# Mixer convolution accumulated in two PSUM banks, gates on two banks, pooled means without the wide count table, 25 taps ahead of the gates

## What was changed

The accumulator of the 31-tap convolution moves from the SBUF tile `cacc` to PSUM banks 4 and 5, and the last tap writes `cacc`. The gate products use banks 0 and 1 in turn (before: 0 to 3), and the branch products banks 2 and 3 (before: 4 and 5). The output product and the transposes after it use other banks. The count table `invc` has 16 columns for each channel tile in place of 256; columns behind these are scaled by the constant 1/w with the subtraction in the same instruction. The GLU product goes straight into the convolution's input, with its last 96 columns made again for the state rows. 25 is the number up to which taps stand before the gates (taps 1 to 24), so that the six taps at the three places complete the convolution and none is left for the second eight gate tiles.

```diff
 N_OUT = D // CH
 KH = KT // 2
 ORDER = (0, 2, 3, 1)
-TAPS_EARLY = 17
+TAPS_EARLY = 25
 TAIL = 96
 RMS_EPS, LN_EPS = 1e-6, 1e-5
 LP = HP + NPR
...
     conv_rows = pa("conv_rows", [NB * HC // 2, 2, BW])
     sconv_rows = pa("sconv_rows", [NB * HS, BW])
     ws_rows = pa("ws_rows", [P, 4, P])
-    invc = pa("invc", [P, CT, NPR])
+    invc = pa("invc", [P, CT, HP + 1])
     pext = pa("pext", [P, CT, EP])
     prm = pa("prm", [P, CT, NPRM])
     wsT = pa("wsT", [P, 4, P])
...
     TURN_BANK = (1, 2)
 
 
-    NORM_BANK = (banks[0], banks[1], banks[2], banks[6], banks[0], banks[1])
+    NORM_BANK = (banks[4], banks[5], banks[6], banks[3], banks[4], banks[5])
+    OUT_BANK = (banks[4:7], banks[0:3])
+    conv_ps = banks[4:6]
 
     block = ctx.enter_context(nc.Block())
 
...
                         pattern=[[-1, P]], channel_multiplier=1).then_inc(const, 1)
 
         g.memset(before[:, :], 1.0).then_inc(const, 1)
-        g.iota(invc[:, :, :], pattern=[[0, CT], [1, NPR]], base=1, channel_multiplier=0,
+        g.iota(invc[:, :, :], pattern=[[0, CT], [1, HP + 1]], base=1, channel_multiplier=0,
                allow_small_or_imprecise_dtypes=True)
         pool.wait_ge(const, 4)
         g.affine_select(out=before[:, :], in_=before[:, :], compare_op=ALU.is_gt, fill=0.0, base=0,
...
         def tails():
 
             pe.wait_ge(sem("z_done"), 1)
+            pe.wait_ge(sem("glu_tail"), 1)
             pe.wait_ge(sem("ln_cent"), 2)
             pe.wait_ge(sem("ln_root"), 2)
             for x, k0 in enumerate((0, 2, 8)):
...
             g = i * 8 + j
             if j % 2 == 0:
                 pe.wait_ge(sem("lo_done"), i * 8 + (2 * (N_PROJ + j // 2) + 1))
-            if isinstance(i, int) and g < 4:
+            if isinstance(i, int) and g < 2:
                 pe.wait_ge(sem("pj_ev"), 13 + g)
             else:
-                pe.wait_ge(sem("gate_sg"), g - 3)
-            split_product(banks[j % 4][:, 0:T], q, 0, KT, cols,
+                pe.wait_ge(sem("gate_sg"), g - 1)
+            split_product(banks[j % 2][:, 0:T], q, 0, KT, cols,
                           lambda k: xh[:, k, :], lambda k: xl[:, k, :], 0,
                           i * 8 + (2 * (N_PROJ + j // 2) + 2) if j % 2 == 0 else None).then_inc(sem("gate_mm"), 1)
             pe.wait_ge(sem("br_ready"), i + 1)
-            if not (isinstance(i, int) and g < 2):
+            if isinstance(i, int) and g < 2:
+                pe.wait_ge(sem("pj_ev"), 15 + g)
+            else:
                 pe.wait_ge(sem("gp_done"), g - 1)
-            out = banks[4 + j % 2][:, 0:T]
+            out = banks[2 + j % 2][:, 0:T]
             split_product(out, q, KT, CT, cols, lambda k: brh[:, i * CT + k, :],
                           lambda k: brl[:, i * CT + k, :], 0).then_inc(sem("br_mm"), 1)
             if extra:
...
 
             q = c % 2
             t0, n = TILES[t]
-            out = banks[3 * q + t][0:n, 0:CH]
+            out = OUT_BANK[q][t][0:n, 0:CH]
+            if c == 0 and t == 2:
+                pe.wait_ge(sem("tail_done"), 2)
             if c >= 2:
                 pe.wait_ge(sem("wo_add"), NT * (c - 2) + t + 1)
             for k in range(k0, k1):
...
         out_tile(N_OUT - 1, 0)
         out_tile(N_OUT - 1, 1)
         pe.wait_ge(sem("wo_add"), NT * (N_OUT - 1))
-        pe.wait_ge(sem("tail_done"), 2)
         norm_rows(0)
         out_tile(N_OUT - 1, 2)
         norm_rows(1)
...
         norm_rows(2)
         logits(1)
         logits(2)
-        keep_clock(6, banks[5])
+        keep_clock(6, banks[2])
 
         pe.wait_ge(sem("both_done"), 1)
         pe.wait_ge(sem("count_w"), 1)
...
                 last = mm(banks[6][:, t * NE:(t + 1) * NE], (before_r if u == t else ones_r)[0:n, :], both[0:n, u, :],
                           start=(u == 0), stop=(u == t))
         last.then_inc(sem("cum_mm"), 1)
-        keep_clock(1, banks[5])
+        keep_clock(1, banks[2])
 
 
         def rows_in(i):
...
             act.wait_ge(sem("gate_mm"), g + 1)
             if not (isinstance(i, int) and g < 2):
                 act.wait_ge(sem("gp_done"), g - 1)
-            f(sig[j % 2][:, :], banks[j % 4][:, 0:T], ACT.Sigmoid).then_inc(sem("gate_sg"), 1)
+            f(sig[j % 2][:, :], banks[j % 2][:, 0:T], ACT.Sigmoid).then_inc(sem("gate_sg"), 1)
 
         def next_hi(i, j, kn=KT + CT):
 
...
         own.last()
         own.step(v.tensor_tensor(sum16[64:128, 15:], sum8[64:128, 15:], sum8[64:128, 7:-8], ALU.add))
         own.last()
+        early = HP + 1
         for n, (w, sums) in enumerate(zip(WINDOWS, (sum2[:, 0, :], sum4[:, 0, :], sum8, sum16))):
             q, ct = slice(64 * (n % 2), 64 * (n % 2) + 64), n // 2
-            v.tensor_tensor(vn[q, ct, 0:NPR], sums[q, HP:LP], invc[q, ct, :], ALU.mult)
-            last = v.tensor_scalar(smp(vn[q, ct:ct + 1, :])[:, 0], sums[q, LP:].rearrange("p (b s) -> p b s", b=NB)[:, :, HP:],
-                                   1.0 / w, None, ALU.mult)
+            v.scalar_tensor_tensor(vn[q, ct, early:NPR], sums[q, HP + early:LP], 1.0 / w, proj[q, ct, early:NPR],
+                                   ALU.mult, ALU.subtract)
+            v.scalar_tensor_tensor(smp(vn[q, ct:ct + 1, :])[:, 0],
+                                   sums[q, LP:].rearrange("p (b s) -> p b s", b=NB)[:, :, HP:], 1.0 / w,
+                                   smp(proj[q, ct:ct + 1, :])[:, 0], ALU.mult, ALU.subtract)
+            last = v.tensor_tensor(vn[q, ct, 0:early], sums[q, HP:HP + early], invc[q, ct, :], ALU.mult)
         own.step(last)
         own.last()
-        v.tensor_tensor(vn[:, :, :], vn[:, :, :], proj[:, 0:2, :], ALU.subtract).then_inc(sem("pool_ready"), 1)
+        v.tensor_tensor(vn[:, :, 0:early], vn[:, :, 0:early], proj[:, 0:2, 0:early], ALU.subtract).then_inc(sem("pool_ready"), 1)
 
 
         dve.wait_ge(sem("pj_ev"), 6)
         dve.wait_ge(sem("prep_done"), 2)
-        own.step(v.tensor_tensor(proj[:, 2:4, :], proj[:, 2:4, :], proj[:, 4:6, :], ALU.mult))
+        v.tensor_tensor(cext[:, :, HC:LC], proj[:, 2:4, 0:NPR], proj[:, 4:6, 0:NPR], ALU.mult)
+        own.step(v.tensor_tensor(seg(cext, LC, HC)[:, :, :, HC:], smp(proj[:, 2:4, :]), smp(proj[:, 4:6, :]), ALU.mult))
         own.last()
-        v.tensor_copy(cext[:, :, HC:LC], proj[:, 2:4, 0:NPR])
-        own.step(v.tensor_copy(seg(cext, LC, HC)[:, :, :, HC:], smp(proj[:, 2:4, :])))
-        own.last()
+        v.tensor_tensor(proj[:, 2:4, T - TAIL:T], proj[:, 2:4, T - TAIL:T], proj[:, 4:6, T - TAIL:T], ALU.mult).then_inc(sem("glu_tail"), 1)
         conv_parts = [(ct, part) for ct in range(CT) for part in range(2)]
 
         def tap_view(ext, base, hist, ct, part, k):
...
         def acc_view(acc, ct, part):
             return acc[:, ct, 0:NPR] if part == 0 else smp(acc[:, :, :])[:, ct]
 
+        def conv_view(ct, part):
+
+            if part == 0:
+                return conv_ps[ct][:, 0:NPR]
+            return conv_ps[ct][:, NPR:T].rearrange("p (b s) -> p b s", b=NB)
+
         conv = sem("conv_step")
         for ct, part in conv_parts:
-            v.tensor_scalar(acc_view(cacc, ct, part), tap_view(cext, LC, HC, ct, part, 0),
+            v.tensor_scalar(conv_view(ct, part), tap_view(cext, LC, HC, ct, part, 0),
                             prm[:, ct, PRM["dw"]:PRM["dw"] + 1], prm[:, ct, PRM["dwb"]:PRM["dwb"] + 1],
                             ALU.mult, ALU.add).then_inc(conv, 1)
 
...
 
             for n, (ct, part) in enumerate(conv_parts):
                 dve.wait_ge(conv, k * 4 + (n - 3))
-                acc = acc_view(cacc, ct, part)
-                v.scalar_tensor_tensor(acc, tap_view(cext, LC, HC, ct, part, k), prm[:, ct, bass.ds(k, 1)], acc,
+                acc = conv_view(ct, part)
+                out = acc_view(cacc, ct, part) if isinstance(k, int) and k == CW - 1 else acc
+                v.scalar_tensor_tensor(out, tap_view(cext, LC, HC, ct, part, k), prm[:, ct, bass.ds(k, 1)], acc,
                                        ALU.mult, ALU.add).then_inc(conv, 1)
 
         def br_low(n, val):
...
             dve.wait_ge(sem("br_mm"), g + 1)
             if not (isinstance(i, int) and g < 2):
                 dve.wait_ge(sem("mg_add"), g - 1)
-            v.tensor_tensor(prod[j % 2][:, :], sig[j % 2][:, :], banks[4 + j % 2][:, 0:T], ALU.mult).then_inc(sem("gp_done"), 1)
+            v.tensor_tensor(prod[j % 2][:, :], sig[j % 2][:, :], banks[2 + j % 2][:, 0:T], ALU.mult).then_inc(sem("gp_done"), 1)
             dve.wait_ge(sem("gp_done"), g + 1)
             if isinstance(i, int) and g == 0:
                 dve.wait_ge(sem("merged_zero"), 1)
...
             for t, (_, n) in enumerate(TILES):
                 dve.wait_ge(sem("wo_mm"), NT * c + t + 1)
                 xc = x_tok[0:n, t, c * CH:(c + 1) * CH]
-                v.tensor_tensor(xc, xc, banks[3 * (c % 2) + t][0:n, 0:CH], ALU.add).then_inc(sem("wo_add"), 1)
+                v.tensor_tensor(xc, xc, OUT_BANK[c % 2][t][0:n, 0:CH], ALU.add).then_inc(sem("wo_add"), 1)
```

## The computation

```python
proj = xn @ w_in                                  # split: pool, conf, sconv, sgu, gate
# a: windowed means (windows 2, 4, 8, 16, the count capped at the start) minus the row itself
means = (cs[end] - cs[end - w]) / minimum(pos + 1, w)
br_a = einsum(means - a, pool_w) * pool_scale
# b: GLU, causal depthwise convolution of width 31, layernorm, silu
glu = g_lin * sigmoid(g_gate)
cb = causal_dwconv(ext_b, conf_dw) + conf_dw_b    # 31 taps
br_b = silu(layernorm(cb))
# c: short convolution (3 taps);  d: chunked spatial mix of layernorm(v)
for i, br in enumerate((br_a, br_b, br_c, br_d)):
    merged += sigmoid(a_gate[i]) * (br @ w_branch[i])
out = merged @ w_out                              # then residual, rmsnorm, experts
```

## Baseline

| | before |
|---|---|
| median of 3 runs | 610.12 us (608.46 to 611.41) |
| profiled execution, its own time | 607.07 us |
| its span | 605.1 us |
| PE busy | 555.8 us (92%) |
| DVE busy | 309.8 us (51%) |
| ACT busy | 179.2 us (30%) |
| POOL busy | 173.8 us (29%) |

### One profiled run, no edit

One profiled execution on the slowest core, in us unless ns is written; L12 is line 12 of the kernel. 1 busy time (PEld: TensorE's weight loads), 2 busy tenths in 40 slices (PEclk: granted clock), 3 DMA queues, 4 the chain that ended last, 5 costly groups with the idle time before them and its releaser, 6 DMA issues.

```text
span 605.1 us, 8634 instructions
## 1 busy us (share of the span) xinstructions
PE 555.8 (92%) x3240; PEld 403.9 (67%) x3240; DVE 309.8 (51%) x503; ACT 179.2 (30%) x295; POOL 173.8 (29%) x87
## 2 busy tenths in 40 slices
PE   6989987499669999999889999999999999999992
PEld 4889986499659999999855537364553737364431
DVE  3999999869957454331672133214141332314316
ACT  6443434224216433453232211121211121121123
POOL 2855884435607667636030000000000000000002
PEclk8999997699969999999979999999999999999997
DMA  9852543404322534537295969799897979794902
GB/s 275 243 177 95 195 137 101 133 24 137 102 87 88 174 118 144 168 123 296 81 426 208 422 266 429 299 425 370 356 402 320 427 291 426 303 386 160 395 3 87
DMA packets 51634, 140.68 MB, mean 232 GB/s; under 512 B 3744, under 2 KB 38255, under 8 KB 39295
## 3 DMA queue, kind: packets, MB, share of 16 engines
q1 hardware_dynamic: 51287, 140.30, 61.0%
q10 hardware_dynamic: 320, 0.01, 0.0%
HBM read 138.54 MB, written 2.14 MB: 232 GB/s over the span
## 4 chain that ended last, share of the span: by engine, by line
PE 69%; DVE 19%; issue 7%; ACT 2%; DMA 1%; DVEq 1%; SPq 0%; ACTq 0%
PE bank L795 18%; PE bank L825 9%; PE bank L841 7%; PE bank L772 6%; PE bank L560 6%; PE bank L561 6%; PE bank L562 6%; DVE cacc L1334 5%; DVE merged L1363 2%; PE bank L696 2%; PE bank L866 1%; PE bank L697 1%; PE bank L698 1%; DVE invc L1258 1%; DMA g1b<-in_norm_g 1%
## 5 line engine op out<-in xcount | busy, mean ns | idle before, releaser
L464 POOL TENSOR_TENSOR wl<-raw,wh 128x1024 fp32r<-128x1024 f32 (+1 forms) x56 | 158.7, 2855 | 119.6 <-ACT wh L991 109.5
L560 PE MATMUL bank<-xh,wh 128*128 128x320 f32 x384 | 122.4, 319 | 0.8 <-POOL wl L464 0.8
L561 PE MATMUL bank<-xl,wh 128*128 128x320 f32 x384 | 119.8, 312 | 0.0
L562 PE MATMUL bank<-xh,wl 128*128 128x320 f32 x384 | 119.7, 312 | 0.0
L795 PE MATMUL bank<-wgu,xgT 128*64 128x512 f32 x512 | 112.8, 594 | 0.0
L506 POOL TENSOR_TENSOR x_tok<-x_tok,gfb 128x512 f32<-128x512 f32 (+1 forms) x2 | 3.3, 1656 | 288.4 <-ACT x_tok L1218 288.4
L795 PEld LDWEIGHTS bank<-wgu,xgT 128*64 128x64 f32 x512 | 36.1, 137 | 69.4 <-issue 68.5
L560 PEld LDWEIGHTS bank<-xh,wh 128*128 128x128 f32 x384 | 73.6, 192 | 2.7 <-POOL wl L464 1.1
L561 PEld LDWEIGHTS bank<-xl,wh 128*128 128x128 f32 x384 | 73.6, 192 | 0.6 <-issue 0.4
L562 PEld LDWEIGHTS bank<-xh,wl 128*128 128x128 f32 x384 | 73.3, 191 | 0.0
L1334 DVE SCALAR_TENSOR_TENSOR cacc<-cext,prm,cacc 128x256 f32<-128x256 f32 x120 | 71.5, 669 | 0.0
(11 more groups left out here) (233 smaller groups left out, 787.4 us busy)
## 6 DMA issues: line engine op xcount, KB each, us to landing
wgu<-in_w_gate SPq DMA_DIRECT2D x32, 1024.0 KB, 8.9
wgu<-in_w_up SPq DMA_DIRECT2D x32, 1024.0 KB, 11.0
wd<-in_w_down SPq DMA_DIRECT2D x32, 1024.0 KB, 11.3
raw<-in_w_in SPq DMA_DIRECT2D x23, 1024.0 KB, 5.3
raw<-in_w_branch SPq DMA_DIRECT2D x16, 256.0 KB, 5.5
raw<-in_w_out SPq DMA_DIRECT2D x4, 1024.0 KB, 4.9
x_tok<-in_x_prompt SPq DMA_DIRECT2D x2, 512.0 KB, 3.8
raw<-in_w_in SPq DMA_DIRECT2D x2, 512.0 KB, 8.3
```

The source lines that it names most:

```text
L464: g.tensor_tensor(wl[q][:, rows, :], raw[q][:, rows, :], wh[q][:, rows, :].bitcast(F32), ALU.subtract).then_inc(sem("lo_done"), 1)
L560: mm(out, w_h, mh(m0 + k), start=(k == 0), stop=False)
L561: mm(out, w_h, ml(m0 + k), start=False, stop=False)
L562: last = mm(out, w_l, mh(m0 + k), start=False, stop=(k == kn - 1))
```

## Expected

The prediction took TensorE to bound the kernel, with five mixer stops for VectorE, 26 us in all. Its terms, 8 (transposes) + 10.7 (merges, last tap) + 2 (clock), together 21 us, gave 589 us, range 581 to 597.

## Measured

Change in run time: -3.6%.

The changed kernel takes 587.77 us (median of 4 runs, 585.85 to 588.15) against 609.29 us for the kernel before in the same comparison (608.14 to 611.41). The medians lie 21.5 us apart; the ratio is 0.9637 with a 95% interval of 0.96 to 0.9673, so 3.6% faster. The forecast was 589 us, with 581 to 597 as the range.

What follows compares the result with a forecast made beforehand.

Steps and rivals of the forecast that it cites:

- Tap instructions of 0.31 us on a bank, 96 of them in 30 us from about 46 us, VectorE free near 77 us: Early convolution taps: with a PSUM accumulator they run as undisturbed ones do, leaving VectorE free before gate tile 0.
- Pooled means, a wait of 2.0 us removed: TensorE's stop for VectorE's pooled means in the mixer: the smaller count table removes its 2.0 us.
- The wait at the variance of v (5.2 us) removed: TensorE's stop for the square of the centred v: it goes, 5.2 us, since the centring no longer waits for taps.
- The transposes of the normalised v moved by 8 us, their wait staying at about 8 us: Merge 1 starts at about 88.5 us, not 96.58, so transposes move by 8 us, containing the means and variance terms.
- 10.7 us of waits for merges and the last tap removed: Second eight gate tiles: no taps stand there, so waits of 3.0 us (merges) and 7.7 us (last tap) go.
- 2 us of clock regained: TensorE's granted clock after the removed stops: about 2 us regained, estimated from the clock's low slices.
- Two gate banks cost nothing: Gate products on two banks: no cost while each sigmoid follows its product within one tile.

## Afterwards

### Why the prediction came out right, and where its steps missed

The main cause of the 21.5 us is that the convolution's accumulator lies in PSUM banks. A tap (one of the 31 steps of the convolution, four multiply-and-add instructions on VectorE) that has both inputs in SBUF is held up by GpSimd's subtraction beside it; with the accumulator in a bank it isn't. Before, VectorE's taps thus came to an end so late that TensorE waited for what VectorE does behind them. With the accumulator alone put back into SBUF, the changed kernel took 607.39 us, a ratio of 0.997 (0.994 to 1.0001) to the kernel before: no gain was left that the times can tell from none. In the kernel before, with GpSimd's subtractions for six projection chunks cut to a quarter, the 64 early tap instructions, still in SBUF, took 22.30 us in place of 43.5, and the kernel 600.65 us. Both sides of the mechanism are shown. The Trainium skill, "SBUF — State Buffer", section "Who interferes with whom", states the same rule: a VectorE instruction with two SBUF inputs contends with a GpSimd instruction that reads SBUF, and the port pair that they share is an exclusive lock. The traces agree: beside ten subtractions of GpSimd ten of 64 tap instructions with both inputs in SBUF took 2.5 to 3.6 us, while with one input in a bank none of 96 took over 0.49 us.

Point by point:

- **Tap instructions of 0.31 us on a bank, 96 of them in 30 us from about 46 us, VectorE free near 77 us:** the mechanism and the end were right, the start wasn't. They started at 49.22 us, took 28.1 us (0.29 each) and ended at 77.31 us, so two misses partly cancelled. The start came late because the last subtraction of the means and the smaller part of the GLU product, each with two inputs in SBUF, took 2.26 and 2.43 us beside GpSimd. VectorE then had 10 us to spare, so the later start cost nothing behind the taps.
- **Pooled means, a wait of 2.0 us removed:** wrong. The map product (TensorE's first product of the pooled means) started at 43.7 us in place of 42.4, and the wait became 3.9 us. Behind it, from 40 to 50 us, the granted clock was 0.83 in place of 1.00. The step took a smaller table for a shorter time. The four instructions that cap the counts took 6.80 us on 16 columns, against 7.07 us on 256, because GpSimd held them up; and the last subtraction, now of 32 columns and not 640, took 2.26 us beside GpSimd, not 0.83. With the old means put back the kernel took 588.18 us, no different from 587.77. The length of the wait is partly chance: in the changed kernel with the SBUF accumulator the same new subtraction took 0.19 us, and the wait was 1.7 us.
- **The wait at the variance of v (5.2 us) removed:** right, it went.
- **The transposes of the normalised v moved by 8 us, their wait staying at about 8 us:** too large. They moved by 5.3 us (115.0 to 109.7), with the wait at 8.1 us. The prediction let the merge of gate tile 1 (its product with the gate, added up) start at 88.5 us; it ran at 91.85 us, 3.35 us later. Of these about 1.7 us were lost in the prediction itself: TensorE in the kernel before was ready for the variance, which stands ahead of that merge, only at 89.9 us (its product started at 95.1 us after a wait of 5.2), and the merge came 0.35 us behind it in the changed kernel. The other 1.6 us are TensorE's: it came to the variance at 91.5 us, because the wait for the pooled means and the lower clock behind it had cost more than the 0.8 us gained at a wait for GpSimd's low halves, which was gone. The chain from that merge to the transposes was 0.6 us shorter, 17.8 us in place of 18.4: the first four instructions of the short convolution took 6.39 us beside GpSimd in place of 4.18, but the merge's addition took 0.49 in place of 2.02 us, and the product with the normaliser 1.32 in place of 2.57.
- **10.7 us of waits for merges and the last tap removed:** right in size. Between the transposes and the convolution's mean the changed kernel gained 11.9 us (17.2 less 5.3). The reason given was half of it: the prediction put this down to no taps standing between the merges, while with eight taps still there, and the accumulator in banks, the wait for the last tap was 1.9 us and that for merges nil. That kernel took 592.84 us, 5.1 us more than the changed one. Its experts started 3.9 us later, behind that wait and a stretch of 9 us with the clock at 0.81 in place of 1.00; 1.4 us lay in the experts, where the taps have no part. So some 4 to 5 us of the 21.5 hang on the order, and they count in the time only once the accumulator is in banks: the same order with it in SBUF took 607.39 us.
- **2 us of clock regained:** it agrees with the traces, though it wasn't tried by itself. Behind the wait of 7.7 us the granted clock was 0.74 from 172 to 182 us; without that wait it was 1.00 over the same products (154.9 to 163.9 us). The four products of the convolution's mean took 432 ns each in place of 741, and from there to the experts the lead grew from 17.2 to 19.3 us.
- **Two gate banks cost nothing:** right, no wait of TensorE for a sigmoid is in the profile.

The terms of the sum, 8 + 10.7 + 2 = 20.7 us, stand against 5.3 + 11.9 + 2.1 = 19.3 us between the two profiled executions. The miss of 2.7 us at the transposes was partly made up by 1.2 us more than forecast on the stretch behind them. The medians lie 21.5 us apart, 2.2 us more than the profiled executions: the profiled one of the kernel before took 607.07 us, 2.2 us under its median of 609.29. The traces don't show where those 2.2 us are. So it is partly luck that the median came within 1.3 us of the 589 us forecast, while the mechanism that carried the forecast was right.

### What to carry to other kernels

When GpSimd works on SBUF beside VectorE, compare the same VectorE instruction with and without it: here 0.31 and 0.66 us on the mean. Look at single instructions too: the mean of 0.66 was a few of 2.5 us among many of 0.3 and 0.5. Where a chain of two-input instructions decides the end, an accumulator in a free bank takes it out of the contention; reordering the chain without that only moved the wait (the kernel with the new order and the accumulator in SBUF took 607.39 us). And shrinking an instruction's columns saves nothing while it is held up by its neighbour.

### What the runs showed of the hardware that was not expected

The hold did not fall evenly. In the kernel before, the 128x64 taps took 1042 ns on the mean and the 128x256 taps between them 474, against 281 and 481 with the accumulator in a bank. The single instructions say how: each of ten subtractions of GpSimd held one tap, for 2.5 or 3.6 us, and each time it was a 128x64 one. It isn't a rule that small ones are held: with GpSimd's subtractions cut to 0.74 us each, one 128x256 tap took 0.96 us and one 128x64 tap 0.82. Which tap stands next when GpSimd begins seems to decide; that wasn't tried by itself. An instruction with a single SBUF tensor input can be held too. VectorE's timeline of the changed kernel has the four that cap the counts and the first four of the short convolution:

```profile
16.18 6.80 DVE L1264 TENSOR_SCALAR invc<-invc 64x16 f32<-64x16 f32 x4
92.78 6.39 DVE L1423 TENSOR_SCALAR proj<-zext,prm 128x256 f32<-128x256 f32 x4
```

Each is four instructions, of 1.7 and 1.6 us on the mean. The Trainium skill, in the page and section named above, lists `tensor_scalar` among the operations that can contend in a mode that uses two ports, when its operands meet that mode's conditions; these rows agree with that. The last tap of the same kernel reads a bank and writes SBUF. Its four instructions took 0.31 us each although GpSimd was at work from 134.25 to 140.67 us (GpSimd's row below), so an output in SBUF alone didn't hold them up:

```profile
136.01 1.25 DVE L1350 SCALAR_TENSOR_TENSOR cacc<-cext,prm,bank 128x256 f32<-128x256 f32 x4
```

```profile
134.25 6.42 POOL L466 TENSOR_TENSOR wl<-raw,wh 128x1024 fp32r<-128x1024 f32 x2 [6.53 <-ACT wh L997]
```
